# Four equal k ranges instead of five unequal ones in the first phase of a hybrid decoder block

## The edit

The ranges become four of four k tiles (two pairs) each. The order of the groups in the first and in the last range changes with it, and the summing of the next range's columns stands behind group `RQ0` in every range but the last. In the code the number of ada_w rows and columns per slot, the places of the steps, sums and additions all follow from `FIRST_PAIRS`.

```diff
-FIRST_PAIRS = ((0,), (1, 2), (3, 4), (5, 6), (7,))
+FIRST_PAIRS = ((0, 1), (2, 3), (4, 5), (6, 7))
 STAGES = len(FIRST_PAIRS)
-FIRST_ORDER = ((0, RV0, 1, RQ0, 2, RK0, 3),) + ((0, 1, RV0, 2, 3, RQ0, RK0),) * (STAGES - 2) + ((0, RV0, 1, RQ0, 2, RK0, 3),)
-SUM_BEHIND = (RK0,) + (RQ0,) * (STAGES - 2) + (None,)
+FIRST_ORDER = ((0, 1, RV0, 2, 3, RQ0, RK0),) * (STAGES - 1) + ((RV0, 0, 1, RQ0, 2, 3, RK0),)
+SUM_BEHIND = (RQ0,) * (STAGES - 1) + (None,)
```

## What the kernel has to compute

```python
# x (1, 256, 2048); w_in (2048, 16384); ada_w (2048, 6 * 2048); all float32
c_act = silu(c)
mod = c_act @ ada_w[l] + ada_b[l]
sh1, sc1, g1, sh2, sc2, g2 = split(mod, 6)
u = rms_norm(x, mix_norm_pre) * (1.0 + sc1) + sh1
y = token_mixer(u, w_in, ret_w_o, moba_w_o, w_out)   # starts with proj = u @ w_in
x = x + (1.0 + g1) * rms_norm(y, mix_norm_post)
u = rms_norm(x, ffn_norm_pre) * (1.0 + sc2) + sh2
y = conv_ffn(u, ffn_w_up, ffn_conv_w, ffn_conv_b, ffn_w_down)
x = x + (1.0 + g2) * rms_norm(y, ffn_norm_post)
```

## Where the time went without the edit

| what | value |
|---|---|
| median of 3 runs | 1895.29 us (1893.87 to 1898.11) |
| profiled execution, its own time | 1893.85 us |
| its span | 1892.2 us |
| PE busy | 1811.7 us, 96% |
| DVE busy | 1339.1 us, 71% |
| ACT busy | 871.2 us, 46% |
| mean granted TensorE clock | 0.984 |
| waits of PE for the ada_acc steps, 28 to 240 us | 18.2 us in 4 waits, longest 9.8 |

### Profiler output for the unedited kernel

The page is one execution under the profiler, slowest core; times in us unless marked ns, Lnnn a source line. Parts: engine busy times, 40 slices in busy tenths (PEclk is TensorE's granted clock), DMA queues, the critical chain, the costliest instruction groups (busy, mean ns, idle before and its releaser), DMA issues.

```text
span 1892.2 us, 25057 instructions
## 1 busy us (share of the span) xinstructions
PE 1811.7 (96%) x8792; PEld 1524.4 (81%) x8792; DVE 1339.1 (71%) x1930; ACT 871.2 (46%) x1005; POOL 100.5 (5%) x141
## 2 busy tenths in 40 slices
PE   3789999999999999999989988999999999999998
PEld 3677888887888888888778877888888888888886
DVE  5888788878676767687787666777666777755545
ACT  5333455344454545454434446444444444444444
POOL 0000011111111111111110000000000000000000
PEclk9889999999999999999999998999999999999999
DMA  9998777787878787877775653555555555555552
GB/s 342 344 329 296 241 241 244 257 268 235 272 242 267 246 270 245 276 245 272 261 267 201 243 178 111 193 185 185 192 179 197 179 192 185 183 194 200 189 189 111
DMA packets 251889, 432.66 MB, mean 229 GB/s; under 512 B 10308, under 2 KB 109300, under 8 KB 251184
## 3 DMA queue, kind: packets, MB, share of 16 engines
q1 hardware_dynamic: 232032, 360.77, 58.0%
q0 software_dynamic: 18688, 67.33, 9.6%
q10 hardware_dynamic: 1104, 3.70, 0.5%
HBM read 429.66 MB, written 2.10 MB: 228 GB/s over the span
## 4 chain that ended last, share of the span: by engine, by line
PE 72%; DVE 13%; DMA 9%; issue 3%; ACT 2%; SPq 0%; POOLq 0%; DVEq 0%; ACTq 0%
PE ps L823 17%; PE ps L513 9%; PE ps L515 9%; PE ps L514 9%; PE ps L826 9%; DMA ada_ring<-in_ada_w 8%; DVE w_low L1272 4%; PE ps L864 4%; PE ps L865 4%; PE ps L863 4%; DVE ada_acc L1345 3%; DVE ada_acc L1298 3%; PE ps L535 1%; PE ps L603 1%; PE ps L573 1%
## 5 line engine op out<-in xcount | busy, mean ns | idle before, releaser
L1272 DVE TENSOR_TENSOR w_low<-stage,w_high 128x1024 fp32r<-128x1024 f32 x608 | 742.5, 1222 | 312.9 <-ACT w_high L909 296.9
L909 ACT ACTIVATE w_high<-stage 128x1024 fp32r<-128x1024 f32 x552 | 583.8, 1061 | 787.5 <-PE ps L515 413.0
L513 PE MATMUL ps<-w_high,lhs 128*128 128x512 f32 x1280 | 507.3, 396 | 3.3 <-DVE w_low L1272 3.3
L515 PE MATMUL ps<-w_high,lhs 128*128 128x512 f32 x1280 | 500.4, 391 | 0.0
L514 PE MATMUL ps<-w_low,lhs 128*128 128x512 f32 x1280 | 500.1, 391 | 0.0
L823 PE MATMUL ps<-lhs,w_high 128*128 128x512 f32 x1408 | 386.3, 396 | 2.2 <-issue 2.2
L1298 DVE SCALAR_TENSOR_TENSOR ada_acc<-ada_ring,c_act,ada_acc 128x256 f32<-128x256 f32 x480 | 230.5, 480 | 117.9 <-DMA ada_ring<-in_ada_w 114.7
L513 PEld LDWEIGHTS ps<-w_high,lhs 128*128 128x128 f32 x1280 | 241.7, 189 | 54.4 <-issue 3.6
L515 PEld LDWEIGHTS ps<-w_high,lhs 128*128 128x128 f32 x1280 | 241.3, 189 | 51.4
L514 PEld LDWEIGHTS ps<-w_low,lhs 128*128 128x128 f32 x1280 | 241.7, 189 | 48.7
L823 PEld LDWEIGHTS ps<-lhs,w_high 128*128 128x128 f32 x1408 | 241.7, 190 | 35.1 <-issue 2.5
(11 more groups left out here) (190 smaller groups left out, 1137.2 us busy)
## 6 DMA issues: line engine op xcount, KB each, us to landing
stage<-in_w_in SPq DMA_DIRECT2D x100, 1024.0 KB, 6.3
stage<-in_ffn_w_up SPq DMA_DIRECT2D x176, 512.0 KB, 4.4
ada_ring<-in_ada_w POOLq DMA_DIRECT2D x128, 512.0 KB, 6.7
stage<-in_ffn_w_down SPq DMA_DIRECT2D x44, 1024.0 KB, 5.0
ada_first<-in_ada_w SPq DMA_DIRECT2D x64, 512.0 KB, 8.0
stage<-in_w_in SPq DMA_DIRECT2D x56, 512.0 KB, 8.4
stage<-in_ret_w_o SPq DMA_DIRECT2D x16, 1024.0 KB, 5.5
stage<-in_moba_w_o SPq DMA_DIRECT2D x16, 1024.0 KB, 5.1
```

Of the source, the lines that this page charges most:

```text
L513: pe.matmul(acc, hi, w_high[:, slot, k, :], start=kt == 0, stop=False)
L515: last = pe.matmul(acc, lo, w_high[:, slot, k, :], start=False, stop=kt == KT - 1)
L909: act.activation(w_high[:, h % 4, :, :], stage[:, slot, 2 * (h % 2):2 * (h % 2) + 2, :], ACT.Copy).then_inc(high_ready, 1)
L1272: dve.tensor_tensor(w_low[:, h % 4, :, :], stage[:, slot, 2 * (h % 2):2 * (h % 2) + 2, :], w_high[:, h % 4, :, :].bitcast(F32), ALU.subtra ...
```

## Forecast, written ahead of the run

VectorE's chain was taken to bound the first phase, whose end alone moves the total: second sum 81.7, full ranges of 48.7 and 49.8 us to 180.2, end 229.3 against 234, net about -4.5 us; 1891 us, range 1888 to 1895.

## Measured

Run time stayed within half a per cent, down by 0.37%.

| | before | after |
|---|---|---|
| median, us | 1894.68 (19 runs) | 1886.44 (19 runs) |
| lowest to highest, us | 1886.75 to 1899.23 | 1880.83 to 1891.31 |
| ratio | 1 | 0.9963, 95% interval 0.9952 to 0.9973 |
| profiled execution, us | 1893.85 | 1885.91 |
| VectorE additions into `gate_b` | 32 | 24 |

What follows compares the result with a forecast made beforehand.

Steps and rivals of the forecast that it cites:

- The chain through the ranges is VectorE's: Ranges of the first 234 us: VectorE's weight splits and accumulation steps set the pace; full ranges last 48.7 and 49.8 us.
- A first range twice as wide delays the first product: Start of the phase: 8.4 MB of ada_w instead of 4.2, 10.8 us more transfer; first product near 44.7 instead of 36.2.
- The second sum at about 81.7 us: After the first product: 14 splits at 1.14 us and 15 steps at 1.28 put this sum at 81.7, before 64.7.
- The last range is TensorE's alone: Last range, no next accumulation: 43.4 busy us plus two tile pairs of about 2.75 us, ending near 229.3, before 234.
- Behind the phase nothing moves the total: After the first 234 us: TensorE busy almost without gap, so only the end of this phase's matmuls moves the total.
- One boundary of five is removed: Between ranges: one boundary of five ranges goes, and with it the 8 VectorE additions of one range.
- The other side: First range's 26.8 MB at 335 to 347 GB/s: sum slips to about 88, total 1897 us; slower by over 0.2% 0.11.

## Afterwards

### Why the forecast had the direction right and the size wrong

The main cause of the measured gain: before, the first range had only two k tiles, so TensorE had 18.75 us of matmul in the 28.5 us that VectorE needed for its splits and the 16 accumulation steps for the next, full range, and waited 9.77 us for them. With four k tiles in the first range that wait is 2.94 us, and all waits for accumulation in the phase fall from 18.2 to 12.4 us. The first product starts 5.9 us later, and the way from there to the end of the phase is 12.6 us shorter. So the phase ends 6.7 us earlier (233.7 to 227.0), and the kernel is 7.0 us faster (5.1 to 9.1).

- *The chain through the ranges is VectorE's, and a full range repeats at 48.7 and 49.8 us.* The times are right: 48.6 and 49.9 us between the sums after. That the chain is VectorE's is only partly so. With VectorE's steps for the second range halved in the kernel before, the second sum came 4.3 us earlier, at 60.41 instead of 64.74 us; it is VectorE's by 4 us only, and behind it the transfers, at 387 GB/s, were next. With the same steps halved in the kernel after, VectorE was busy 7.3 us less, and the second sum did not come earlier (79.93 against 79.82 us): VectorE waited 9.5 us for ScalarE, and ScalarE for TensorE.
- *A first range twice as wide delays the first product from 36.2 to near 44.7 us.* Here the forecast failed, in size: it came at 42.10, a cost of 5.9 us and not 8.5. The accumulation ended at 36.87 us, where I wrote "near 38" (28.05 plus the 10.8 us of transfer that I had added would even be 38.9). And from there to the first product it took 5.2 us, not 6.7: I priced the 16 summing matmuls at the 3.54 us of a later boundary, where TensorE had stood still for 9.77 us and the granted clock was 0.50; here it came from the 32 transposes of x, waited 2.35 us, had a granted clock of 0.87, and took 2.14.
- *The second sum at about 81.7 us.* It came at 79.8, earlier by most of what the start had been over-priced. That VectorE's work between took 35.7 us, close to the 35.2 forecast, is partly luck: its steps followed each other's starts at 1.20 us instead of 1.28, about 1.2 us less in 15, and it waited 1.5 us for ScalarE, which I had not counted.
- *The last range is TensorE's alone and the phase ends near 229.3.* It ended at 227.0: 1.8 us of the difference was there at the last sum (178.35 against 180.2), the rest is the window itself, 48.6 us against the 49.1 forecast. Against 234 before, that made -4.7 us in the forecast (which called it -4.5), where the traces show -6.7.
- *Behind the phase nothing moves the total.* I put this term at nothing, and no run shows that it is. With the phase's true 6.7 us, the median that I started from, 1895.29, would give 1888.6 us, which is still inside my range. The other 2.2 us down to 1886.44 lie elsewhere: 0.6 because 19 runs of the kernel before have a lower median (1894.68) than the first three, and 1.5 of the 8.2 us between the medians that the phase does not explain. The stretch behind the phase took 1655.0 us before and 1653.4 after, and 1651.4 to 1655.3 in six kernels of this study; why it varies is open.
- *One boundary of five is removed.* Only part of the story. Five ranges with the full ones first and the two short ones last took 1888.62 us (ratio 0.9960), a gain that the runs cannot tell from that of the change, without removing any; the phase then ended at 229.5, 4.2 us earlier than before. With a short range second, behind a full first one, the kernel took 1897.72 us (0.9998), no gain. So it matters most that no short range stands where a full one is being prepared; merging the two short ranges, together with the other order of groups in the last range, which was not tried alone, is worth the other 2.5 us of the phase, as far as one trace of each kernel shows.
- *The other side: transfers at 335 to 347 GB/s make it 1897 us.* Did not happen: 387 GB/s from 28 to 128.4 us. The 335 stands in no row that I had; the two windows of the kernel before have 347 and 327. I had read these as what the transfers can do, but the window after that answers to them, 79.8 to 128.4 us, moved 387, so they were no limit.

So the term that was mis-sized is the delay of the first product: forecast 8.5 us, measured 5.9. Of these 2.6 us, 1.9 were left at the second sum and 1.8 at the last, so an error at the start passes nearly whole through the windows that repeat. The range was too narrow at its low end as well: 1888 against a median of 1886.44. It had no room for both this error and what differs behind the phase.

### What to carry to other kernels

In a pipeline of stages where one engine prepares stage n+1 while another works off stage n, price each stage as the longer of "work of n" and "preparation of n+1": a short stage to get started sooner is paid back as a wait when a full one follows it (9.77 us here, 2.94 with a full one in front). Take the price of an operation at a boundary from a row with the granted clock that is expected there, and take a rate of transfer as a limit only from a window where somebody waits for the transfers.

### What the runs showed of the hardware

The time of the 16 one-column matmuls of a sum goes by the granted clock of their stretch: 3.54 us at 0.50 (behind waits of 9.77, 7.09 and 2.94 us and most of those near 3.5), 2.14 us at 0.87 (behind 2.35), and 1.92 us at 1.00 (behind 1.29, in the kernel after with cheaper steps). The wait just before is not enough to tell it: behind waits of only 0.83 and 0.95 us two first sums took 2.43 us at 0.77 (short range second) and 2.64 us at 0.70 (the kernel after with cheaper steps). The full-size matmuls show the two levels: before, their starts lie 0.427 us apart from 36.9 to 40.6 us at a granted clock of 0.50 (1.2 GHz), and 0.227 apart from 41.2 to 49.8 us at 1.00 (2.4 GHz).

```profile
36.81 0.63 PE L604 MATMUL ps<-w_low,lhs 128*128 128x512 f32 x1
37.24 0.63 PE L605 MATMUL ps<-w_high,lhs 128*128 128x512 f32 x1
...
41.19 0.39 PE L513 MATMUL ps<-w_high,lhs 128*128 128x512 f32 x1
41.42 0.40 PE L514 MATMUL ps<-w_low,lhs 128*128 128x512 f32 x1
```

The Trainium skill, in "TensorE: Matmul & The Clock Gate", section "Wait — 56ns, not 53.3ns?", gives 426.7 ns and about 215.7 ns between starts for 512 columns. The trace agrees on the first; on the second it shows 227 ns for these fp32r products, and the trace decides.

VectorE's split of a 128x1024 float32 tile took 1222 ns (group by line, 608 instructions). The Trainium skill, in "VectorE: DVE Perf Modes", section "The TRN2 errata — SBUF-src ops pay a fixed extra latency per instruction", has (N+151)/0.96 ns for a float32 `tensor_tensor` addition, which for N = 1024 gives an estimate of 1224 ns; the trace agrees. On a busy VectorE the next instruction starts 1.14 us after it (47.58 to 48.72 us before).

The transfers held 387 GB/s for 100 us in the kernel after. The Trainium skill, in "HBM Reference", section "Specifications (TRN2)", names about 358 GB/s per core when both cores of a pair stream and about 425 for one alone; this case, with one core running, shows 387.
